# RWKV chunks of a two-layer trunk: products spread over four 64x64 parts of TensorE, two elementwise steps moved to GpSimd

## The chip, the core and the metric

One core of a Trainium2 chip runs the whole program. The metric is device time in microseconds, the median of several runs. All numbers below are of one profiled execution unless a median is named.

## The reference, cut to what matters

Two layers run one after the other. Each has a feed-forward part, a token mixer (attention, a convolution and an RWKV-7 recurrence, merged by an output projection) and a second feed-forward part. Only the RWKV part is touched:

```python
def wkv7_step(S, inp):
    r, w, k, v, kk, a = inp
    sk = jnp.einsum('bhvk,bhk->bhv', S, -kk)
    S = S * w[:, :, None, :] + sk[..., None] * (kk * a)[:, :, None, :] + v[..., None] * k[:, :, None, :]
    return S, jnp.einsum('bhvk,bhk->bhv', S, r)
...
    s_fin, o = lax.scan(wkv7_step, s0.astype(f32), xs)
    o = layer_norm(o, hv(p['rw_ln_w']), hv(p['rw_ln_b']), GN_EPS)
    o = o + jnp.sum(r * k * p['rw_rk'].astype(f32), axis=-1, keepdims=True) * v
```

There are 512 prompt tokens, 4 heads and 64 columns per head. The second summand of the last line is the "bonus".

## The kernel before

The program is written by hand as one instruction stream per engine; semaphores join the streams, and each engine runs in the order in which its code is written. So a wait at the head of a stream holds everything behind it. TensorE (PE) multiplies, VectorE (DVE) and ScalarE (ACT) read PSUM, GpSimd (POOL) does a few copies, SyncE (SP) issues the DMAs.

The scan over 512 tokens is done in 8 chunks of 64 tokens. Heads lie in pairs: `m` is the pair, `h` one of the two halves of the partitions (`HEADS`, 0 to 63 and 64 to 127). Each product is a 64x64 weight block against 64 or 128 moving columns in full f32. The code's one `pe.matmul` of f32 operands is two LDWEIGHTS and two MATMUL rows in the trace (where the code has 16 products, the rows read x32). Below, **product** means one `pe.matmul`. Weights that lie in partitions `h` and a result that goes to partitions `h` use one of the two diagonal 64x64 parts of the array; the other two parts are unused here.

The stage has these steps, in each layer:

- *Stack and mats* (`pe_rw_stack`, `pe_rw_mats`): per-chunk transposes of the decayed keys and values, and the triangular matrices `mats`, masked by DVE (L2288 to L2293).
- *Inverse* (`pe_rw_chunks`, loop over `n`, 6 levels): a triangular 64x64 inverse per chunk and head is doubled level by level. Each level n = 1 to 4 has 32 products y (L2174), a mask by DVE (L2297), 32 products dx and 32 products dxT per layer's two pairs (L2191, L2194), and four additions by DVE (L2311, L2312). Level 0 is a start, level 5 has no dx. Between masks and additions DVE also does one tile of `dve_merged_lo` (L2452), the low part of the merged attention output, and after level 0 it does `dve_bonus_in` (L2274, L2276).
- *wu* (L2203): 32 products with 128 moving columns, copied out half by ACT (L2260) and half by DVE (L2317).
- *Trans* (L2211 to L2214): for each pair, chunk and half four products in a row, 128 in all; DVE adds the results (L2322, L2323), ACT copies `hh` (L2264).
- *Recurrence* (loop over `c`): per chunk 4 products for the next state (L2228) that DVE completes (L2329), and 12 products for the outputs (L2236 to L2238): one with the state, two with data of the chunk alone.
- *Output* (`act_rw_chunks` L2268, then `pe_rw_out`): ACT copies the outputs when all are done, and the normalisation and the output projection follow. SP loads the projection's weights from the third tile on after the semaphore `o_mm` (in `sp_mixer`).

In the output step PE waits for the bonus product (`bonus_in`) and, at its first projection unit, for the low parts (`ml_ready`).

Of the kernel before, what the change touches and what calls it, by code (L numbers as in the profile page):

```python
# [59 lines left out]
def constants():  # L60
# [37 lines left out]
    for b in (0, 64):  # L98
        for o in (0, 8):
# [23 lines left out]
                  "bonus_in", "g_centered", "oc_ready", "merged_ready"),  # L123
    "act_stage": ("c_act", "state_rows", "lora_act", "gates_ready", "w_ready", "osquared", "oroot"),
    "pool_stage": ("qz_ready",),
# [21 lines left out]
    "act_step": 15, "akv_mm": 2, "akv_out": 2, "bonus_mm": 1, "bonus_used": 1, "cg_sig": 1, "cmean": 1, "cmp_mid": 2, "cmp_out": 2, "cmp_sum": 1,  # L147
    "conv_in": 32, "conv_state_out": 1, "conv_state_t": 1, "croot": 2, "csq": 2, "cum_ready": 2, "cvar": 2, "de_ready": 5,
    "decayed": 2, "dm_ready": 3, "do_ready": 4, "dp_ready": 3, "dpt_out": 4, "dpt_ready": 3, "ds_ready": 3,
    "dve_step": 210, "dx_mm": 10, "fa_out": 8, "fb_mm": 8, "gD_in": 16, "gmean": 1, "groot": 2, "gsq": 2, "gvar": 2,  # L150
# [3 lines left out]
    "p_exp": 26, "p_used": 22, "pe_in": 64, "pool_step": 5, "pt_a": 26, "pt_ready": 26, "pv_ready": 26,  # L154
# [4 lines left out]
    "vpage_in": 288, "wc_in": 128, "win_ready": 2, "wkv_st": 64, "wu_mm": 2, "wu_out": 1, "wu_out_d": 1, "wwin_in": 32,  # L159
    "x_cos": 6, "x_ready": 12, "xc_a": 2, "xc_d": 2, "xc_p": 4, "xc_t": 2, "y_masked": 12, "y_mm": 12,   # L160
# [18 lines left out]
def trunk(nc, a, o):  # L179
    es = ExitStack()  # L180
    with es:
# [1965 lines left out]
        def pe_rw_mats(pe, T, m, first=0, last=2):  # L2147
            for n in range(first, last):
# [5 lines left out]
                for c in range(NCH):  # L2154
                    for h in HEADS:
                        ins = pe.matmul(ps[h, 4 + 2 * n + c // 4, col(c % 4, P)], v[h, m, c, :],
                                        ar[h, m, c].rearrange("p s t -> p (s t)"), start=True, stop=True)
                ins.then_inc(S("mat_mm"), 1)

        def pe_rw_chunks(pe, T):  # L2160
# [4 lines left out]
            for n in range(6):  # L2165
                for m in range(2):
                    if n == 0:
                        pe.wait_ge(S("mats_ready"), at("mats_ready", 2 * m + 1))
                        pe.wait_ge(S("stack_out"), at("stack_out", 5 + m))
                    else:  # L2170
                        pe.wait_ge(S("x_ready"), at("x_ready", 2 * (n - 1) + m + 1))
                    for c in range(NCH):
                        for h in HEADS:
                            ins = pe.matmul(ps[h, m, col(c)], mats[h, m, 0, c, :],  # L2174
                                            ident[h, h] if n == 0 else xi[h, m, c, :], start=True, stop=True)
                    ins.then_inc(S("y_mm"), 1)
                if n == 0:
                    pe.wait_ge(S("mats_ready"), at("mats_ready", 4))
                    pe.wait_ge(S("stack_out"), at("stack_out", 8))
                    for m in range(2):  # L2180
                        for c in range(NCH):
                            for h in HEADS:
                                ins = pe.matmul(ps[h, 6 + m, col(c)], mats[h, m, 2, c, :], vst_[h, m, c, :],
                                                start=True, stop=True)
                        ins.then_inc(S("akv_mm"), 1)
                    continue
                for m in range(2):
                    pe.wait_ge(S("y_masked"), at("y_masked", 2 * n + m + 1))
                    for c in range(NCH if n < 5 else 0):
                        for h in HEADS:  # L2190
                            pe.matmul(ps[h, 2 + m, col(c)], xT[h, m, c, :], yy[h, m, c, :], start=True, stop=True)  # L2191
                    for c in range(NCH):
                        for h in HEADS:
                            ins = pe.matmul(ps[h, 4 + m, col(c)], yy[h, m, c, :], xT[h, m, c, :], start=True,  # L2194
                                            stop=True)
                    ins.then_inc(S("dx_mm"), 1)

            for m in range(2):
                pe.wait_ge(S("akv_out"), at("akv_out", m + 1))
                pe.wait_ge(S("x_ready"), at("x_ready", 11 + m))  # L2200
                for c in range(NCH):
                    for h in HEADS:
                        ins = pe.matmul(ps[h, 2 * m + c // 4, col(c % 4, P)], xT[h, m, c, :],  # L2203
                                        ag[h, m, c].rearrange("p s n -> p (s n)"), start=True, stop=True)
                ins.then_inc(S("wu_mm"), 1)
            for m in range(2):
                bg, bh_, br = ((4, 5, 6), (7, 0, 1))[m]
                pe.wait_ge(S(("wu_out", "wu_out_d")[m]), at(("wu_out", "wu_out_d")[m], 1))
                for c in range(NCH):
                    for g, h in enumerate(HEADS):  # L2210
                        pe.matmul(ps[h, bg, col(c)], wu[h, m, c, 0, :], bst[h, m, c, :], start=True, stop=True)  # L2211
                        pe.matmul(ps[h, bh_, col(c)], bst[h, m, c, :], wu[h, m, c, 1, :], start=True, stop=False)
                        pe.matmul(ps[h, bh_, col(c)], kst[h, m, c, :], vst_[h, m, c, :], start=False, stop=True)
                        ins = pe.matmul(ps[h, br, col(c)], wu[h, m, c, 0, :], mats[h, m, 1, c, :], start=True,  # L2214
                                        stop=True)
                ins.then_inc(S("trans_mm"), 1)
# [4 lines left out]
            for c in range(NCH):  # L2221
                for m in range(2):
                    if c == 1:
                        pe.wait_ge(S("hh_out"), at("hh_out", m + 1))
                    if c:
                        pe.wait_ge(S("st_ready"), at("st_ready", 2 * c - 1 + m))
                        for h in HEADS:
                            ins = pe.matmul(ps[h, 2 + m, col(c)], gT[h, m, c, :], state(h, m, c), start=True, stop=True)  # L2228
                        ins.then_inc(S("st_mm"), 1)
                for m in range(2):  # L2230
                    bo = (4, 7)[m]
                    if c == 0:
                        pe.wait_ge(S("st_ready"), at("st_ready", m + 1))
                    for h in HEADS:
                        if c:
                            pe.matmul(ps[h, bo, col(c)], state(h, m, c), rwt[h, m, c, :], start=True, stop=False)  # L2236
                        pe.matmul(ps[h, bo, col(c)], wu[h, m, c, 1, :], mats[h, m, 1, c, :], start=c == 0, stop=False)
                        ins = pe.matmul(ps[h, bo, col(c)], vst_[h, m, c, :], mats[h, m, 3, c, :], start=False, stop=True)  # L2238
                    if c == NCH - 1:
                        ins.then_inc(S("o_mm"), 1)  # L2240
# [4 lines left out]
        def act_rw_chunks(act, T, link):  # L2245
            for m in range(2):
                for n, dst in enumerate((bst[:, m], kst[:, m], vst_[:, m], ag[:, m, :, 0, :])):
                    act.wait_ge(S("stack_t"), at("stack_t", 4 * m + n + 1))
                    act.activation(dst, ps[:, n, :].rearrange("p (c n) -> p c n", c=NCH), ACT.Copy)\
                        .then_inc(S("stack_out"), 1)  # L2250
            for m in range(2):
# [465 lines left out]
```

## Time and profile before

| | us |
|---|---|
| runs before | 2555.91, 2562.18, 2558.03 (median 2558.03) |
| the profiled execution's own time | 2553.32 |
| its span, first to last instruction | 2551.6 |
| PE busy in the span | 2438.2 (96%) |
| DVE busy | 1367.3 (54%) |
| ACT busy | 881.6 (35%) |
| POOL busy | 28.5 (1%) |

The chunk stage of the first layer stands at about 750 to 815 us of the span and that of the second at about 2008 to 2073 us. A MATMUL's busy time in the profile includes the time until its result is written, so that PE can read as busy while its products start far apart: the start times of successive rows give the rate.

### The profile page before, as it was taken

To read this page: it belongs to the slowest core of one execution; us is meant where nothing else is said; L and a number is where in the kernel's file an instruction comes from. 1 tells how busy PE (TensorE), PEld (TensorE's weight loads), DVE (VectorE), ACT (ScalarE), POOL (GpSimd) and SP (SyncE) were. 2 spreads that over 40 slices of the span, in tenths; PEclk is the share of its full clock that TensorE was granted. 3 is DMA by queue.
4 is the path that set the end of the run, shared out by engine and by line. 5 is a ranking of instruction groups with operands and counts; after the bars stand their busy time and mean duration, and the time that the engine had idled before them with its cause. 6 is when DMAs were issued, how large, how long until landed. Compare 5 with 4: busy or idle time off the path is not lost.

```text
span 2551.6 us, 54356 instructions
## 1 busy us (share of the span) xinstructions
PE 2438.2 (96%) x23419; PEld 2318.4 (91%) x23419; DVE 1367.3 (54%) x2025; ACT 881.6 (35%) x1540; POOL 28.5 (1%) x34
## 2 busy tenths in 40 slices
PE   8999999998989899999999999999998888999998
PEld 7999999996678899999999999999866788999997
DVE  4444326867876754442364442279667766544423
ACT  5222224226731442322242322241476224322222
POOL 0000000010000000000000000000100000000000
PEclk9999999998999999999999999999989999999999
DMA  3333233513020223333323332353311111333332
GB/s 121 91 90 90 88 94 96 121 48 102 8 75 19 73 83 90 91 91 94 90 73 91 91 94 86 92 127 95 75 45 41 42 39 54 105 90 90 91 93 73
DMA packets 407030, 206.97 MB, mean 81 GB/s; under 512 B 51748, under 2 KB 403790, under 8 KB 406784
## 3 DMA queue, kind: packets, MB, share of 16 engines
q1 hardware_dynamic: 406864, 204.55, 28.2%
q8 instruction: 130, 2.13, 0.4%
q14 instruction: 36, 0.29, 0.0%
HBM read 197.86 MB, written 11.30 MB: 82 GB/s over the span
## 4 chain that ended last, share of the span: by engine, by line
PE 84%; DVE 11%; ACT 3%; issue 1%; DMA 0%; SPq 0%; DVEq 0%; ACTq 0%
PE ps L569 22%; PE ps L572 22%; PE ps L570 21%; PE ps L330 2%; PE ps L331 2%; PE ps L332 2%; PE ps L293 2%; PE ps L366 1%; DVE wks L1578 1%; PE ps L1452 1%; PE ps L1470 1%; PE ps L1507 1%; PE ps L2144 1%; DVE wks L2048 1%; PE ps L2191 1%
## 5 line engine op out<-in xcount | busy, mean ns | idle before, releaser
L569 PE MATMUL ps<-xnH,wH 128*128 128x260 f32 x3232 | 845.5, 283 | 8.3 <-DVE wL L557 4.9
L570 PE MATMUL ps<-xnL,wH 128*128 128x260 f32 x3232 | 840.7, 282 | 0.0
L572 PE MATMUL ps<-xnH,wL 128*128 128x260 f32 x3232 | 650.2, 283 | 0.0
L569 PEld LDWEIGHTS ps<-xnH,wH 128*128 128x128 f32 x3232 | 609.3, 189 | 11.7 <-ACT rstd L410 5.9
L570 PEld LDWEIGHTS ps<-xnL,wH 128*128 128x128 f32 x3232 | 607.3, 188 | 0.2
L557 DVE TENSOR_TENSOR wL<-nat,wH 128x1024 fp32r<-128x1024 f32 (+1 forms) x336 | 390.1, 1182 | 401.1 <-ACT wH L553 400.0
L572 PEld LDWEIGHTS ps<-xnH,wL 128*128 128x128 f32 x3232 | 497.5, 188 | 0.0
L553 ACT ACTIVATE wH<-nat 128x1024 fp32r<-128x1024 f32 (+1 forms) x336 | 343.2, 1024 | 431.2 <-DMA nat<-in_ffn_down 196.5
L569 PE MATMUL ps<-actH,wH 128*128 128x260 f32 x1296 | 338.7, 283 | 0.0
L570 PE MATMUL ps<-actL,wH 128*128 128x260 f32 x1296 | 338.7, 283 | 0.0
L572 PE MATMUL ps<-actH,wL 128*128 128x260 f32 x1296 | 261.0, 282 | 0.0
L570 PEld LDWEIGHTS ps<-actL,wH 128*128 128x128 f32 x1296 | 244.2, 188 | 0.0
L569 PEld LDWEIGHTS ps<-actH,wH 128*128 128x128 f32 x1296 | 243.8, 188 | 0.1
L632 ACT ACTIVATE actH<-sg 128x520 f32 (+1 forms) x88 | 56.3, 639 | 489.5 <-DVE sg L654 489.5
L572 PEld LDWEIGHTS ps<-actH,wL 128*128 128x128 f32 x1296 | 199.7, 188 | 0.0
L650 DVE TENSOR_TENSOR ps<-ps,rstd 128x520 f32<-128x520 f32 x88 | 62.2, 707 | 222.9 <-PE ps L572 222.9
L644 DVE TENSOR_TENSOR sg<-ps,rstd 128x520 f32<-128x520 f32 x88 | 61.5, 699 | 213.2 <-PE ps L572 213.0
L330 PE MATMUL ps<-xnH,wH 128*128 128x260 f32 x288 | 99.3, 345 | 17.0 <-DVE xnL L493 15.3
L658 DVE TENSOR_TENSOR actL<-sg,actH 128x520 f32 (+1 forms) x88 | 61.7, 701 | 79.9 <-ACT actH L632 79.9
L629 ACT ACTIVATE sg<-sg 128x520 f32<-128x520 f32 x88 | 56.2, 639 | 132.9 <-DVE sg L644 132.9
L1519 ACT ACTIVATE big<-ps,wks 128x31 f32<-128x31 f32 (+4 forms) x192 | 83.2, 455 | 34.4 <-DVE wks L1580 34.4
L1104 DVE SCALAR_TENSOR_TENSOR big<-big,vec 128x512 f32<-128x512 f32 x120 | 85.8, 779 | 0.0
(381 smaller groups left out, 3236.3 us busy)
## 6 DMA issues: line engine op xcount, KB each, us to landing
nat<-in_ffn_gate SPq DMA_DIRECT2D x88, 512.0 KB, 3.7
nat<-in_ffn_up SPq DMA_DIRECT2D x88, 512.0 KB, 3.7
nat<-in_ffn_down SPq DMA_DIRECT2D x64, 512.0 KB, 4.1
nat<-in_w_in SPq DMA_DIRECT2D x36, 512.0 KB, 3.7
nat<-in_ffn_down SPq DMA_DIRECT2D x32, 384.0 KB, 3.4
nat<-in_w_out SPq DMA_DIRECT2D x48, 128.0 KB, 2.8
big<-in_cmp_w SPq DMA_DIRECT2D x16, 256.0 KB, 5.8
nat<-in_w_in SPq DMA_DIRECT2D x16, 256.0 KB, 3.1
```

Source lines behind the costliest of these rows:

```text
L330: pe.matmul(out, wH[:, slot(u), k, :], xh, start=first, stop=False)
L553: act.activation(wH[:, slot(u), 0:nk, :], nat[:, slot(u), 0:nk, :], ACT.Copy).then_inc(S("hi_ready"), 1)
L557: dve.tensor_tensor(wL[:, slot(u), 0:nk, :], nat[:, slot(u), 0:nk, :], wH[:, slot(u), 0:nk, :].bitcast(F32), ALU.subtract).then_inc(S("lo_ ...
L569: pe.matmul(out, wH[:, slot(u), k, :], x[:, t], start=first and k == 0, stop=False)
L570: pe.matmul(out, wH[:, slot(u), k, :], xl[:, k0 + k, t], start=False, stop=False)
L572: ins = pe.matmul(ps[:, bank + h, 0:HALF], wL[:, slot(u), k, :], x[:, half(h)], start=False, stop=last and k == nk - 1)
L632: act.activation(dst, sg[:, c:c + 1, :], ACT.Copy).then_inc(S("ah_ready"), 1)
L644: dve.tensor_tensor(halves(sg[:, c, :]), pair(4 * c), halves(rstd[:, :]), ALU.mult)\
L650: dve.tensor_tensor(pair(4 * c + 2), pair(4 * c + 2), halves(rstd[:, :]), ALU.mult)\
L658: dve.tensor_tensor(lo, sg[:, c:c + 1, :], hi.bitcast(F32), ALU.subtract).then_inc(S("gu_used"), 1)
L1104: dve.scalar_tensor_tensor(out=cT[:, t, 0:SEQ], in0=x, scalar=w, in1=cT[:, t, 0:SEQ], op0=ALU.mult, op1=ALU.add).then_inc(S("tap"), 1)
L1519: ins = act.activation(prob[:, u % 2, g, c:c + nk], ps[:, 2 * (u % 2) + g, c:c + nk], ACT.Exp, scale=SCALE, bias=negm[:, n:n + 1], accum_o ...
```

## The change

A helper `far(m)` swaps the two partition halves for pair m = 1. Matrices of pair 1 (`bst`, `kst`, `vst_`, `mats`, `xi`, `wu`) now lie in the other half than its keys, `xT` and `yy`, so the products of pair 1 use the two off-diagonal parts of the array, and the loops alternate the pairs. The inverse's levels run over halves `q` of the chunks (both pairs together); dx and dxT have only the 32 columns that a level alters. `xT` of pair 1 is brought to its half by two extra products with 512 columns. The sums of the outputs that need no state are taken out of the recurrence and opened once per PSUM bank, ahead of it. The bonus product and six low parts move from DVE to POOL.

```diff
+        def far(m):
+            return HEADS[::-1] if m else HEADS
+        def part(v, q):
+            return v[:, :, 4 * q:4 * q + 4, :]
+        def level_cols(v, n, side):
+            return v.rearrange("p (x s w) -> p x s w", s=2, w=1 << n)[:, :, side, :]
...
-                    for h in HEADS:
-                        ins = pe.matmul(ps[h, n, col(c)], v[h, c, :], ident[h, h], start=True, stop=True)
+                    for h, f in zip(HEADS, far(m) if n < 3 else HEADS):
+                        ins = pe.matmul(ps[f, n, col(c)], v[h, c, :], ident[h, h], start=True, stop=True)
...
+            for h, f in zip(HEADS, far(1)):
+                ins = pe.matmul(ps[h, 4, :], ident[f, f], mats[f, 1, 0].rearrange("p c n -> p (c n)"), start=True,
+                                stop=True)
+            ins.then_inc(S("y_mm"), 1)
...
+            for n in range(1, 6):
+                for q in range(2):
+                    pe.wait_ge(S("x_ready"), at("x_ready", 2 if n == 1 else 2 * (n - 1) + q + 1))
+                    for c in range(4 * q, 4 * q + 4):
+                        for m in range(2):
+                            for h, f in zip(HEADS, far(m)):
+                                ins = pe.matmul(ps[h, 2 * q + m, col(c % 4)], mats[f, m, 0, c, :], xi[f, m, c, :], start=True,
+                                                stop=True)
                     ins.then_inc(S("y_mm"), 1)
+                for q in range(2):
+                    pe.wait_ge(S("y_masked"), at("y_masked", 2 * n + q + 1))
...
+                    for c in range(4 * q, 4 * q + 4) if n < 5 else ():
+                        for m in range(2):
+                            for h, f in zip(HEADS, far(m)):
+                                pe.matmul(ps[f, 2 * q + m, col(c % 4, CH // 2)], xT[h, m, c, :], level_cols(yy[h, m, c, :], n, 0),
+                                          start=True, stop=True)
+                    for c in range(4 * q, 4 * q + 4):
+                        for m in range(2):
+                            for h in HEADS:
+                                ins = pe.matmul(ps[h, 4 + 2 * q + m, col(c % 4, CH // 2)], yy[h, m, c, :],
+                                                level_cols(xT[h, m, c, :], n, 1), start=True, stop=True)
+                    ins.then_inc(S("dx_mm"), 1)
...
+            pe.wait_ge(S("wu_out"), at("wu_out", 1))
+            pe.wait_ge(S("wu_out_d"), at("wu_out_d", 1))
...
+            for c in range(NCH):
+                for n in range(2):
                     for m in range(2):
+                        for h, f in zip(HEADS, far(m)):
+                            w, x = ((wu[f, m, c, 1, :], mats[f, m, 1, c, :]), (vst_[f, m, c, :], mats[f, m, 3, c, :]))[n]
+                            ins = pe.matmul(ps[h, 2 + m, col(c)], w, x, start=c == 0 and n == 0, stop=n == 1,
+                                            skip_group_check=True)
+            ins.then_inc(S("o_mm"), 1)
...
+                    for h in HEADS:
+                        ins = pe.matmul(ps[h, 2 + m, col(c)], state(h, m, c), rwt[h, m, c, :], start=False, stop=True,
+                                        skip_group_check=True)
+            ins.then_inc(S("o_mm"), 1)
...
+        def pool_bonus_in(pool, T, link):
+            pool.wait_ge(S("decayed"), at("decayed", 2))
+            link(pool.tensor_tensor(bb, xm[:, 0:2, :], xm[:, 2:4, :], ALU.mult))
             for n in range(2):
+                ins = pool.tensor_scalar(bb[:, n, :], bb[:, n, :], vec[:, V_RK + n:V_RK + n + 1], None, ALU.mult)
...
+        def pool_merged_lo(pool):
+            for c in range(KE):
+                pool.wait_ge(S("mh_ready"), at("mh_ready", c + 1))
+                pool.tensor_tensor(mL[:, c, :], merged[:, c, :], mH[c].bitcast(F32), ALU.subtract)\
+                    .then_inc(S("ml_ready"), 1)
...
+                    if n < 5:
+                        link(dve.tensor_tensor(x0, x0, dx, ALU.add))
+                    dve.tensor_tensor(xT1, xT1, dxT, ALU.add).then_inc(S("x_ready"), 1)
```

How the order on the engines changes is shown at three places. First PE, from level 0 of the inverse into level 1 (`fT` holds `mats`, `mix` holds `xi`, `xT`, `yy`), before:

```order
L2174 MATMUL ps<-cst,fT 64x64 x32
L2183 MATMUL ps<-mix,fT 64x64 x32
L2174 MATMUL ps<-mix,fT 64x64 x32
L2191 MATMUL ps<-mix 64x64 x16
L2194 MATMUL ps<-mix 64x64 x16
L2191 MATMUL ps<-mix 64x64 x16
L2194 MATMUL ps<-mix 64x64 x16
L2174 MATMUL ps<-mix,fT 64x64 x32
```

And now, the same place:

```order
L2182 MATMUL ps<-cst,fT 64x64 x32
L2185 MATMUL ps<-fT,cst 64x512 x2
L2193 MATMUL ps<-mix,fT 64x64 x32
L2202 MATMUL ps<-mix,fT 64x64 x32
L2212 MATMUL ps<-mix 64x32 x16
L2217 MATMUL ps<-mix 64x32 x16
L2212 MATMUL ps<-mix 64x32 x16
L2217 MATMUL ps<-mix 64x32 x16
L2202 MATMUL ps<-mix,fT 64x64 x32
```

The number of products of a level is the same; dx (L2212) and dxT (L2217) have 32 columns in place of 64, and the two 512-column products are new. Second PE in one step of the recurrence (`big` holds states and `wu`), before:

```order
L2228 MATMUL ps<-big 64x64 x4
L2236 MATMUL ps<-big 64x64
L2237 MATMUL ps<-fT,big 64x64
L2238 MATMUL ps<-fT,mix 64x64
L2236 MATMUL ps<-big 64x64
L2237 MATMUL ps<-fT,big 64x64
L2238 MATMUL ps<-fT,mix 64x64
```

And now, the last rows ahead of the recurrence and its first two steps:

```order
L2252 MATMUL ps<-fT,big 64x64 x4
L2252 MATMUL ps<-fT,mix 64x64 x4
L2266 MATMUL ps<-big 64x64 x4
L2270 MATMUL ps<-big 64x64 x4
L2266 MATMUL ps<-big 64x64 x4
L2270 MATMUL ps<-big 64x64 x4
```

The products with `fT` have left the recurrence and stand ahead of it, so a step has 8 products in place of 16. Third POOL, one piece of the difference:

```order
 L1654 COPY wks<-mix 64x8x4 x2
 L1654 COPY wks<-mid 64x8x4 x2
+L2307 TENSOR_TENSOR big<-mix 128x1040
+L2309 TENSOR_SCALAR big<-big,vec 128x520 x2
+L2316 TENSOR_TENSOR mL<-merged,mHa 128x520 x4
+L2316 TENSOR_TENSOR mL<-merged,mHb 128x520 x2
```

The nine instructions of the bonus and the low parts stand at the end of each layer's POOL stream, behind work that is long done by then.

## Rows read from the trace of the kernel before

**Rows 1.** The page: busy time, share of the span and instructions of each engine.

```profile
PE 2438.2 (96%) x23419; PEld 2318.4 (91%) x23419; DVE 1367.3 (54%) x2025; ACT 881.6 (35%) x1540; POOL 28.5 (1%) x34
```

**Rows 2.** Stretches: start:end, length, busy of PE, PEld, DVE, ACT, POOL, clock, DMA.

```profile
764.43:792.92 28.49, 25.42 (x833) 24.77 (x833) 21.10 (x33) 3.94 (x7) 0.00 (x0) 1.00 0.01 4
...
796.43:808.15 11.72, 10.45 (x288) 10.32 (x285) 3.97 (x5) 1.19 (x2) 0.00 (x0) 1.00 0.01 3
808.15:814.30 6.15, 6.15 (x215) 6.15 (x213) 2.56 (x15) 0.00 (x0) 0.00 (x0) 1.00 0.03 5
...
712.00:727.00 15.00, 11.29 (x201) 9.03 (x199) 12.82 (x23) 7.16 (x13) 0.00 (x0) 0.89 0.41 115
```

**Rows 3.** PE in order of time, level 1: start, length, instruction, [idle before <-releaser].

```profile
764.43 1.15 PE L2191 MATMUL ps<-mix 64*64 64x64 f32 x32 [1.62 <-DVE mix L2297]
...
766.35 1.10 PE L2191 MATMUL ps<-mix 64*64 64x64 f32 x32
767.28 1.10 PE L2194 MATMUL ps<-mix 64*64 64x64 f32 x32
...
769.89 1.15 PE L2174 MATMUL ps<-mix,fT 64*64 64x64 f32 x32 [0.58 <-DVE mix L2312]
```

**Rows 4.** PE in order of time: narrow column tiles of the decode steps, and wu.

```profile
701.47 0.43 PE L1715 MATMUL ps<-wks 128*32 128x15 f32 x16
...
736.63 0.64 PE L1745 MATMUL ps<-mix,wks 128*32 128x128 f32 x16
...
792.92 3.71 PE L2203 MATMUL ps<-mid,mix 64*64 64x128 f32 x64 [0.76 <-DVE mix L2312]
```

**Rows 5.** PE groups by line and shape in two stretches: busy us, mean ns.

```profile
L1715 PE MATMUL ps<-wks 128*32 128x15 f32 x16 | 0.4, 185 | 0.0
...
L1745 PE MATMUL ps<-mix,wks 128*32 128x128 f32 x16 | 0.6, 279 | 0.0
```

**Rows 6.** DVE in order of time, from the masks of `mats` to level 1.

```profile
756.07 0.69 DVE L2292 TENSOR_TENSOR mix<-fT,cst 128x512 f32<-128x512 f32 x1
...
757.52 1.29 DVE L2288 TENSOR_TENSOR fT<-ps,cst 128x512 f32<-128x512 f32 x2
...
761.38 1.23 DVE L2274 TENSOR_TENSOR big<-mix 128x1040 f32<-128x1040 f32 x1
762.65 0.89 DVE L2276 TENSOR_SCALAR big<-big,vec 128x520 f32<-128x520 f32 x2
763.68 1.29 DVE L2297 TENSOR_TENSOR mix<-ps,cst 128x512 f32<-128x512 f32 x2
```

**Rows 7.** DVE groups by line and shape in levels and recurrence: busy us, mean ns.

```profile
L2311 DVE TENSOR_TENSOR mix<-mix,ps 128x512 f32<-128x512 f32 x8 | 5.5, 687 | 4.5 <-PE ps L2194 4.5
...
L2329 DVE TENSOR_TENSOR big<-ps,big 128x64 f32<-128x64 f32 x14 | 2.5, 219 | 4.3 <-PE ps L2228 4.3
```

**Rows 8.** DVE in order of time: wu, trans, first and last addition pair of the recurrence.

```profile
796.73 1.23 DVE L2317 COPY big<-ps 128x1024 f32<-128x1024 f32 x1 [2.04 <-PE ps L2203]
801.41 0.69 DVE L2322 TENSOR_TENSOR big<-big,ps 128x512 f32<-128x512 f32 x1 [3.45 <-PE ps L2214]
...
806.01 0.69 DVE L2322 TENSOR_TENSOR big<-big,ps 128x512 f32<-128x512 f32 x1 [3.19 <-PE ps L2214]
...
808.15 0.36 DVE L2329 TENSOR_TENSOR big<-ps,big 128x64 f32<-128x64 f32 x2 [0.74 <-PE ps L2228]
...
813.84 0.36 DVE L2329 TENSOR_TENSOR big<-ps,big 128x64 f32<-128x64 f32 x2 [0.58 <-PE ps L2228]
```

**Rows 9.** POOL, and DVE beside it, in order of time (561.5 to 566 us).

```profile
561.87 1.29 POOL L1062 TENSOR_TENSOR sq<-mix,big 128x520 f32<-128x520 f32 x1 [1.51 <-DVE mid L1053]
...
563.10 1.06 POOL L1321 COPY wks<-mix 128x512 f32<-128x512 f32 x1
...
563.96 0.77 DVE L1053 TENSOR_TENSOR mid<-mid,sq 128x520 f32<-128x520 f32 x1
...
565.80 0.70 DVE L1053 TENSOR_TENSOR mid<-mid,sq 128x520 f32<-128x520 f32 x1
```

More of the change, by code:

```diff
@@ new lines, in pe_rw_chunks @@
+            pe.wait_ge(S("x_ready"), at("x_ready", 12))
+            for c in range(NCH):
+                for m in range(2):
+                    for h, f in zip(HEADS, far(m)):
+                        ins = pe.matmul(ps[f, 2 * m + c // 4, col(c % 4, P)], xT[h, m, c, :],
+                                        ag[h, m, c].rearrange("p s n -> p (s n)"), start=True, stop=True)
+            ins.then_inc(S("wu_mm"), 1)
+            pe.wait_ge(S("wu_out"), at("wu_out", 1))
+            pe.wait_ge(S("wu_out_d"), at("wu_out_d", 1))
@@ new lines, in pe_rw_chunks @@
+            for c in range(NCH):
+                for m in range(2):
+                    bg, bh_, br = ((4, 5, 6), (7, 0, 1))[m]
+                    for h, f in zip(HEADS, far(m)):
+                        pe.matmul(ps[h, bg, col(c)], wu[f, m, c, 0, :], bst[f, m, c, :], start=True, stop=True)
+                for m in range(2):
+                    bg, bh_, br = ((4, 5, 6), (7, 0, 1))[m]
+                    for h, f in zip(HEADS, far(m)):
+                        ins = pe.matmul(ps[h, br, col(c)], wu[f, m, c, 0, :], mats[f, m, 1, c, :], start=True, stop=True)
@@ new lines, in pe_rw_chunks @@
+            ins.then_inc(S("trans_mm"), 1)
+            for c in range(NCH):
+                for n in range(2):
+                    for m in range(2):
+                        for h, f in zip(HEADS, far(m)):
+                            w, x = ((bst[f, m, c, :], wu[f, m, c, 1, :]), (kst[f, m, c, :], vst_[f, m, c, :]))[n]
+                            ins = pe.matmul(ps[h, (5, 0)[m], col(c)], w, x, start=n == 0, stop=n == 1)
+            ins.then_inc(S("trans_mm"), 1)
+            for c in range(NCH):
+                for n in range(2):
+                    for m in range(2):
+                        for h, f in zip(HEADS, far(m)):
+                            w, x = ((wu[f, m, c, 1, :], mats[f, m, 1, c, :]), (vst_[f, m, c, :], mats[f, m, 3, c, :]))[n]
+                            ins = pe.matmul(ps[h, 2 + m, col(c)], w, x, start=c == 0 and n == 0, stop=n == 1,
+                                            skip_group_check=True)
@@ L2218, in state @@
+            ins.then_inc(S("o_mm"), 1)
             def state(h, m, c):
                 return hh[h, m, 0, :] if c == 1 else st[h, m, c - 1, :]
-            for c in range(NCH):
+            pe.wait_ge(S("o_mm"), at("o_mm", 1))
+            for c in range(1, NCH):
                 for m in range(2):
@@ new lines, in dve_rw_chunks @@
+            dve.wait_ge(S("y_mm"), at("y_mm", 3))
+            link(dve.tensor_tensor(xT[:, 1], ps[:, 4, :].rearrange("p (c n) -> p c n", c=NCH),
+                                   bc4(cst[:, C_LT1:C_LT1 + HD], NCH), ALU.mult))
+            link(dve.tensor_tensor(xT[:, 1], xT[:, 1], bc4(i2, NCH), ALU.add))
+            for n in range(1, 6):
+                mask = levels(n).unsqueeze(1).unsqueeze(1).broadcast_to((P, 2, 4, HD))
+                for q in range(2):
+                    dve.wait_ge(S("y_mm"), at("y_mm", 2 * n + q + 2))
+                    y = ps[:, 2 * q:2 * q + 2, 0:256].rearrange("p m (c n) -> p m c n", c=4)
+                    dve.tensor_tensor(part(yy, q), y, mask, ALU.mult).then_inc(S("y_masked"), 1)
+                for q in range(2):
+                    dve.wait_ge(S("dx_mm"), at("dx_mm", 2 * (n - 1) + q + 1))
+                    dx, dxT = (ps[:, b + 2 * q:b + 2 * q + 2, 0:128].rearrange("p m (x w) -> p m x w", w=1 << n)
+                               for b in (0, 4))
+                    x0, xT1 = (part(v, q).rearrange("p m c n -> p m (c n)")
+                               .rearrange("p m (x s w) -> p m x s w", s=2, w=1 << n)[:, :, :, i, :]
+                               for i, v in enumerate((xi, xT)))
```

146 lines of the change are left out of this document (44 added, 102 removed).

## The prediction

> **What bounds the kernel now.** I read the busy times first, then the stretches of the chunk stage, then PE and DVE in order of time inside them. PE is busy for 96% of the span [rows 1], so the kernel as a whole waits for PE; but the change touches only the chunk stage, about 2 x 60 us, and its worth is read there. Three views matter. In a level of the inverse, PE starts 16 products every 0.93 us (766.35 to 767.28, 32 rows for 16 products) and stands still for 0.58 us at the level's turn, until DVE's last addition [rows 3]. So a product costs 58.3 ns, and the level is PE's work plus DVE's turn. In trans DVE's two additions of the pairs stand 801.41 and 806.01: 64 products in 4.60 us, 72 ns each [rows 8]; PE is the limit and the order of four products on the same part in a row costs 14 ns each. In the recurrence PE is busy without a break (6.15 of 6.15 us [rows 2]) and the addition pairs come every 0.95 us (808.15 to 813.84, six steps [rows 8]); a step has 16 products, 16 x 58.3 = 0.93 us. So there too the products' rate decides, not the chain of states.
>
> **What a product costs when four parts work.** No row has four 64x64 parts at once. The nearest is L1745, whose weights go to four column groups of 32 over the same partitions: 16 MATMULs with 128 columns take 0.64 us and the last 0.28 of them is one MATMUL's own length [rows 4, 5], so they start (0.64 - 0.28) / 15 = 24 ns apart. wu, with two parts and the same 128 columns, has 64 MATMULs in 3.51 us to the next line, 55 ns apart [rows 4]. So twice the parts more than doubled the rate. Lower end for a 64-column product: 58.3 x 24 / 55 = 26 ns; upper end: 58.3, no gain. I take exactly half, 29 ns, since the row is near the lower end.
>
> **32 columns in place of 64.** dx and dxT halve their columns. L1715 has 15 columns and 32 columns of weights on two groups: (0.43 - 0.185) / 15 = 16 ns per MATMUL [rows 4, 5], 32 ns per group. That is far from proportional to 15 columns, so something that goes with the weights sets it. With 64 columns of weights this scales to about what a product costs already. Ends for dxT, which stays on the two diagonal parts: 32 and 58.3 ns; I take 58.3, no gain.
>
> **The sum, per layer.** From the trace of the first layer; the stretch repeats in the second.
>
> 1. *Up to the first dx.* DVE loses the bonus (761.38 to 763.68, 2.3 us [rows 6]), which sat between two steps of the chain. The two `xT` operations of pair 1 (from 756.07) move behind the next masks, whose products end only about 0.6 us later than DVE is then free: -0.6. POOL takes the bonus beside DVE: there one DVE operation with two SBUF inputs took 0.77 in place of 0.70 [rows 9]; few of them fall in the time, I take -0.4, with ends 0 and -1.2. Saved: 1.3.
> 2. *Levels 1 to 5*, 28.49 us from the first dx to wu [rows 2]. Now, per level, from dx on: dx of a half 16 x 29 = 0.47, dxT 0.93, both halves 2.80; result 0.17 later (1.10 - 0.93 [rows 3]); hand-off to DVE 0.1 (the wu row ends at 796.63, DVE starts at 796.73 [rows 4, 8]); two additions of 256 elements; next mask 0.69; hand-off 0.1. An addition of 256 elements lies between 0.22 (64) and 0.69 (512) [rows 7]; on the line between, 0.42. Sum 4.70. Four of these and a last level of 1.87 + 0.17 + 0.1 + 0.42 + 0.1 = 2.66 make 21.5. The low parts are no longer on DVE, and POOL does them in 6 x 1.3 us [rows 9] some 30 us ahead of their use, behind a bonus of about 5 us. Saved: 7.0.
> 3. *wu*: 1.75 (half of 3.51) + 0.2 + 0.1 + copy 1.23 [rows 8] + 0.1 = 3.4 against 3.51, since both copies are now awaited, where pair 0 went ahead before. Saved: 0.1.
> 4. *Trans*, 11.72 us from its first product to the first addition of the recurrence [rows 2]. Now 64 + 64 products and, moved here from the recurrence, 64 more: 192 x 29 = 5.6; result and wait for it 0.27; two state products with result and hand-off 0.39. DVE's four operations (2.9 us from the first 64 products on) and ACT's copies fit beside. 6.3. Saved: 5.4.
> 5. *Recurrence*: eight products per step take 0.47, so the chain of states decides: addition 0.22 [rows 7], hand-off 0.1, two products with result 0.29, hand-off 0.1, 0.71 in place of 0.95. Six steps, saved 1.4; ends 0 and 2.1.
> 6. *After it*: the same work waits for the same signals; the projection's weights are asked for at the end of the recurrence, so they move with it. 0. If they came later than now, ACT would wait for them.
>
> 1.3 + 7.0 + 0.1 + 5.4 + 1.4 = 15.2 per layer, 30.4 for two. The profiled execution took 2553.3 us; 2553.3 - 30.4 = 2522.9. The median of the runs stands 4.7 above it, so I forecast 2527.6, say **2527 us**. A measurement here tells 0.3%, 7.7 us, from no change.
>
> **The rivals.**
>
> *The rate of starts, not the parts.* The 24 ns of L1745 could be the shortest distance at which PE starts MATMULs with wide loads. Then a product of two MATMULs costs 48 ns. Between 29 and 58.3 ns each ns is worth 0.41 us per layer (from the next rival), so 15.2 - 7.8 = 7.4 per layer is left: 2543 us. Against it: the 16 ns of L1715. Chance 0.06. The Trainium skill, TensorE: Matmul & The Clock Gate, section "Wait — 56ns, not 53.3ns?", says that starts never stand closer than about 25 ns however few the columns; by it the sum would be near this rival's. The trace disagrees with it at L1715 (16 ns).
>
> *No gain from four parts.* Products stay at 58.3. A level is then 3.73 + 0.27 + 0.84 + 0.1 + 0.93 = 5.9, wu 5.1, trans 11.9: 1.3 + 2.3 - 1.6 - 0.2 + 1.4 = 3.2 per layer, 2552 us, no change that can be measured. For it: no row shows row halves and column halves at once. Chance 0.07.
>
> *Slower: loads wait for the neighbour.* Two parts over the same partitions share a row half. If a load there had to wait until the other part's MATMUL has streamed, load and stream would take turns, 58 + 58 ns per MATMUL in each row half, 117 ns per product. The change puts 544 products per layer on four parts (32 + 160 + 128 + 32 + 192): 544 x (117 - 58.3) = 32 us lost, less 3.2, twice: 2615 us. It decides from 58.3 + 3.2 / 0.544 = 64 ns per product on. Against it: PE 96% and its loads 91% busy at the same time [rows 1], and four column groups at 24 ns. Chance 0.04. The Trainium skill, the same page, section "The mechanism", says that a load overlaps a running MATMUL only where the row group differs, which speaks against this change. The trace disagrees: loads of the whole array run beside MATMULs of the whole array in most of the span [rows 1].
>
> *The clock falls.* Where PE was busy for 11.29 of 15 us the granted clock was 0.89 [rows 2]; in the chunk stage it was 1.00. A level will now have PE's products in 3.7 of 4.7 us. If a third of the stage's 27 us of products ran at 1.2 in place of 2.4 GHz, 9 us per layer go: 2545 us. Chance 0.05.
>
> **How the numbers follow.** Forecast 0.78, then 0.06, 0.07, 0.04, 0.05. The unknown prices alone reach from 2514 (dxT at 32 ns saves 0.8 more in each of four levels, 26 ns per product another 1.3, the recurrence 0.7) to 2540 (additions at 0.69, recurrence unchanged). With the first and last rival the range is 2514 to 2545; no gain and the slower case are left out. Faster by over 0.3% (below 2550.4): 0.78 + 0.06 + 0.05 and a part of no gain, 0.91. Same 0.05. Slower 0.04.
>
> **What would show it.** y's 16 products of a half start within 0.47 us, and so dx; dxT's within 0.93. Levels repeat every 4.7 us, and DVE's additions, not PE, release the next level. 192 products between wu's copies and the recurrence take 5.6 us. The recurrence steps at 0.7 us with PE waiting for DVE. POOL's nine operations end long before the projection; DVE's next to them are not above 0.8 us. I am wrong if products on four parts start over 40 ns apart, if levels need over 5.5 us, if the clock leaves 1.00 between 757 and 800 us, or if the output step is longer than before by what the chunks gave.

## The result, and the profile after

The changed kernel takes 2551.9 us (median of 7 runs) against 2561.5 us (7 runs of before): ratio 0.9946, 95% interval 0.9927 to 0.9965, that is 9 to 19 us less; the two medians themselves lie 9.6 us apart. The forecast was 30.4 us less. The profiled execution took 2548.3 us, span 2546.5.

Runs of one kernel differ with their mean granted clock (the changed kernel's from 0.979 to 0.987), so they are best compared at one clock. At 0.986, three runs of the changed kernel average 2542.9 us and sixteen of before 2559.4, 16.5 us less; at every clock from 0.981 to 0.987 the difference is 16.2 to 18.4 us. (These are all runs on record of which the clock is known, the repeats of the changed kernel and the runs of before beside the experiments included.) The changed kernel's clock was lower as a rule, 0.983 in the middle against 0.986, and that takes part of the gain out of the medians. Why it was lower stays open.

On the page, the busy row and the chain's shares of the changed kernel, to lay beside [rows 1], and last the chain's shares of before:

```profile
PE 2421.0 (95%) x23427; PEld 2292.7 (90%) x23427; DVE 1350.1 (53%) x2007; ACT 881.3 (35%) x1540; POOL 55.3 (2%) x52
...
PE 84%; DVE 11%; ACT 3%; issue 2%; DMA 0%; DVEq 0%; SPq 0%; ACTq 0%
```

```profile
PE 84%; DVE 11%; ACT 3%; issue 1%; DMA 0%; SPq 0%; DVEq 0%; ACTq 0%
```

PE is busy for 17 us less with almost the same number of instructions, DVE lost 17 us, POOL gained 27. The share of "issue" in the chain, time in which an engine waits for nothing that the profile shows, went from 1% to 2%. The stage of the chunks by stretches, with the columns of [rows 2]:

```profile
755.50:771.38 15.88, 11.98 (x393) 11.00 (x389) 14.37 (x23) 5.38 (x11) 6.77 (x4) 1.00 0.18 52
771.38:795.36 23.98, 19.38 (x833) 18.03 (x833) 13.33 (x28) 2.77 (x5) 6.63 (x6) 1.00 0.02 5
795.36:798.84 3.48, 1.97 (x65) 1.76 (x65) 2.46 (x3) 1.02 (x1) 0.00 (x0) 1.00 0.02 5
798.84:808.17 9.33, 6.79 (x398) 6.41 (x400) 2.66 (x4) 1.08 (x2) 0.00 (x0) 1.00 0.02 5
808.17:812.49 4.32, 4.27 (x105) 3.53 (x101) 2.48 (x14) 0.01 (x1) 0.00 (x0) 1.00 0.02 4
```

| step | before, us | after, us | saved | forecast |
|---|---|---|---|---|
| second stack to the first dx | 15.43 | 15.88 | -0.45 | 1.3 |
| levels | 28.49 | 23.98 | 4.5 | 7.0 |
| wu | 3.51 | 3.48 | 0.0 | 0.1 |
| trans, to the first addition of the recurrence | 11.72 | 9.33 | 2.4 | 5.4 |
| recurrence, to the first output copy | 6.15 | 4.32 | 1.8 | 1.4 |
| sum of a layer | 65.30 | 56.99 | 8.3 | 15.2 |

The second layer takes 57.04 us, so the stage gives 16.6 us in two layers, as much as the runs of like clock show for the whole. PE in order of time in the changed kernel: level 1, the first row of each later level, what ended PE's waits between them, and wu (start, length, instruction, idle before):

```profile
771.38 0.67 PE L2212 MATMUL ps<-mix 64*64 64x32 f32 x32 [0.89 <-DVE mix L2348]
771.86 1.04 PE L2217 MATMUL ps<-mix 64*64 64x32 f32 x30
...
772.77 0.66 PE L2212 MATMUL ps<-mix 64*64 64x32 f32 x30
...
775.95 1.04 PE L2212 MATMUL ps<-mix 64*64 64x32 f32 x30
...
779.84 1.15 PE L2202 MATMUL ps<-mix,fT 64*64 64x64 f32 x60 [0.43 <-issue]
781.32 0.67 PE L2212 MATMUL ps<-mix 64*64 64x32 f32 x32 [0.33 <-DVE mix L2348]
...
783.57 0.60 PE L2212 MATMUL ps<-mix 64*64 64x32 f32 x26 [0.55 <-issue]
...
786.63 0.30 PE L2212 MATMUL ps<-mix 64*64 64x32 f32 x4
787.30 0.60 PE L2212 MATMUL ps<-mix 64*64 64x32 f32 x26 [0.36 <-issue]
...
791.30 1.15 PE L2202 MATMUL ps<-mix,fT 64*64 64x64 f32 x60 [0.97 <-issue]
792.78 2.06 PE L2217 MATMUL ps<-mix 64*64 64x32 f32 x64 [0.33 <-DVE mix L2348]
795.36 1.98 PE L2225 MATMUL ps<-mid,mix 64*64 64x128 f32 x64 [0.52 <-DVE mix L2358]
```

A half's dx, 16 products, takes 0.48 us (771.38 to 771.86), dxT 0.9: 30 and 57 ns a product, about as forecast. Level 1 takes 4.57 us, a little under the forecast 4.70. But then four times PE stands still with no wait to blame, 2.3 us together, and levels 2 to 4 take 5.37, 5.31 and 6.15 us. The chain of waits from 798.8 on shows the same in trans, and larger (start, length, what):

```profile
800.93 1.00 PE ps L2245 x67
801.93 1.11 issue
803.05 1.09 PE ps L2245 x59
...
804.20 0.94 PE ps L2252 x65
805.14 1.36 issue
806.50 1.18 PE ps L2252 x61
```

Between 803.05 and 806.50 PE starts 128 MATMULs in 1.9 us, 15 ns apart, and then waits 1.36. The DMA view of trans has one queue at work, that of the instructions (the GB/s line is in 40 slices of 0.23 us):

```profile
GB/s 0 0 0 0 0 0 70 0 0 0 0 0 0 0 0 0 0 0 0 0 0 0 70 0 0 0 0 0 0 0 0 0 0 0 0 0 0 0 70 0
...
q8 instruction: 3, 0.05, 2.1%
```

Three packets with 0.05 MB together are 16 KB each, and they come 3.7 us apart (slices 7, 23, 39). PE goes on 2.3 to 2.8 us after the start of each of the first two (800.2 and 804.0; 803.05 and 806.50). Last, in the stretch where step 1 lost time, four small DVE operations of the kernel before, the same in the changed kernel, and POOL of the changed kernel:

```profile
749.28 1.01 DVE L1889 SCALAR_TENSOR_TENSOR merged<-wks,vec 128x8 f32<-128x8 f32 x4
```

```profile
755.77 3.21 DVE L1889 SCALAR_TENSOR_TENSOR merged<-wks,vec 128x8 f32<-128x8 f32 x4
```

```profile
755.53 2.39 POOL L2307 TENSOR_TENSOR big<-mix 128x1040 f32<-128x1040 f32 x1 [158.76 <-DVEq L2129]
```

Four DVE operations on 8 elements last 3.21 us in place of 1.01 while POOL does the bonus; the first alone, at 2.17 us, ends with POOL's.

Of the 30.4 us forecast the stages give 16.6, so 13.8 are missing. The theory for them: four parts take instructions faster than they arrive, and POOL's bonus holds DVE. The rivals: the four parts themselves conflict, or another wait hides behind "issue".

### The profile page after: what moved, and what is told of

Read it like the earlier page. It is cut to its first block, busy times and chain, and to the rows that moved or that the text cites. A ratio compares the mean times of both kernels' runs of the same rounds, so it can differ in the third digit from the quotient of the medians.

```text
span 2546.5 us, 54372 instructions
## 1 busy us (share of the span) xinstructions
PE 2421.0 (95%) x23427; PEld 2292.7 (90%) x23427; DVE 1350.1 (53%) x2007; ACT 881.3 (35%) x1540; POOL 55.3 (2%) x52
## 4 chain that ended last, share of the span: by engine, by line
PE 84%; DVE 11%; ACT 3%; issue 2%; DMA 0%; DVEq 0%; SPq 0%; ACTq 0%
PE ps L569 22%; PE ps L572 22%; PE ps L570 22%; PE ps L330 2%; PE ps L331 2%; PE ps L332 2%; PE ps L293 2%; PE ps L366 2%; DVE wks L1578 1%; PE ps L1452 1%; PE ps L1470 1%; PE ps L1507 1%; PE ps L2217 1%; DVE wks L2048 1%; PE ps L1488 1%
```

## The experiments

Stage times are read in each kernel's own trace: the stage from the first product of the second stack to the first copy of the outputs.

**1. The four parts alone undone.**

```diff
         def far(m):
-            return HEADS[::-1] if m else HEADS
+            return HEADS
```

> The changed kernel, but every product stays on the two parts of the array that the kernel before used (the helper that crosses the heads of the second pair of heads returns them uncrossed). Stage meant below: from the first product of the second stack to the first copy of the outputs, 57.0 us in layer 1 of the changed kernel (755.50 to 812.49). Theory (instruction supply): products come no faster than one in about 54 ns for long, four parts do one in 29 ns and then stand idle, two parts do one in 58 ns: undoing the four parts costs little, +1 to +4 us per layer, and the idle stretches of PE that the profile puts down to issue (1.1 and 1.4 us in the products of the transitions, 0.4 to 1.0 us in each level) are gone or under 0.3 us. Rival (the four parts are worth what the rate says: 512 products at 29 ns less): +10 to +15 us per layer.

The stage takes 63.6 us in both layers, 6.6 more than with four parts; the run's ratio to before is 0.9995 (0.9975 to 1.0014). Levels and trans of this kernel:

```profile
769.87:795.86 25.99, 25.39 (x837) 24.73 (x833) 13.87 (x28) 3.95 (x7) 7.50 (x6) 1.00 0.02 5
...
801.03:812.98 11.95, 11.87 (x398) 11.76 (x400) 2.66 (x5) 1.09 (x2) 0.00 (x0) 1.00 0.02 4
```

PE has hardly a gap left (11.87 busy of 11.95), and the stops without a wait are gone, as the theory said: on two parts the products themselves fill the time. The size, 6.6, lies between both expectations. The levels lost 2.0 where their 288 products would give 8.3 at 29 ns each, trans 2.6 where 192 would give 5.6, and wu 1.7. So the rate of the parts is real, and more than half of it is lost in levels and trans. The theory's own size, at most 4, was too small; wu, whose 32 products are one burst, got nearly all of its rate.

**2. GpSimd later.**

```diff
-            pool.wait_ge(S("decayed"), at("decayed", 2))
+            pool.wait_ge(S("y_masked"), at("y_masked", 4))
             link(pool.tensor_tensor(bb, xm[:, 0:2, :], xm[:, 2:4, :], ALU.mult))
```

> The changed kernel, but GpSimd's bonus and low parts start only when the masks of level 1 are made, not right after the second decay. Theory (GpSimd's operation with two inputs holds VectorE's tiny operation on the gates' inputs, 3.21 us for four instead of 1.01): the four take 1.0 to 1.1 us again, and the time from the first product of the second stack to the first product of dx falls from 15.9 to about 13.8 us, 2 us per layer, 4 us in all. Rival (the tiny operation was late for another reason, or the first products wait for something else): no change within 0.5 us there. Second rival (the hold moves along): VectorE's masks and adds of levels 1 to 3 beside GpSimd's two-input work take 0.2 us or more longer each and give the 2 us back.

The four tiny operations take 1.01 us again, and the first dx comes 13.68 us after the first product of the second stack, 2.2 earlier:

```profile
756.05 1.01 DVE L1889 SCALAR_TENSOR_TENSOR merged<-wks,vec 128x8 f32<-128x8 f32 x4
```

The stage takes 54.0 and 55.0 us: 3.0 and 2.1 less than in the changed kernel. The hold is shown. It did not move along: beside POOL's late operation (770.08 to 772.50) DVE's masks take 0.68 us and its additions 0.42, as in the changed kernel; each of them reads one of its inputs from PSUM. The whole took 2538.2 us, ratio 0.9933 (0.9903 to 0.9963), an interval that overlaps the changed kernel's; the traces show the gain, the whole alone does not.

**3. Fewer instructions for as many columns.**

```diff
-                        pe.matmul(ps[h, bg, col(c)], wu[f, m, c, 0, :], bst[f, m, c, :], start=True, stop=True)
...
-                        ins = pe.matmul(ps[h, br, col(c)], wu[f, m, c, 0, :], mats[f, m, 1, c, :], start=True, stop=True)
+                        ins = pe.matmul(ps[h, 4 + 2 * m + c // 4, col(c % 4, P)], wu[f, m, c, 0, :], gr[f, :, m, c, :],
+                                        start=True, stop=True)
```

> The changed kernel, but the two products of the transitions that have the same stationary side (64 columns each) become one of 128 columns, so that as many columns pass with 32 products less per layer (128 instructions of TensorE less). Theory (instruction supply, 54 ns per product): from the first product of the transitions to the first add of the recurrence 9.33 falls by 1.4 to 1.8 us. Rival (the idle 1.1 and 1.4 us are conflicts of the four parts or of the sums in PSUM): as many columns pass, so it stays within 0.3 us.

From its first product to the first addition of the recurrence, trans took 8.18 and 8.85 us in the two layers where the changed kernel has 9.33 and 9.40, so 1.15 and 0.55 less: the theory's 1.4 to 1.8 is missed, the rival's 0.3 too. The changed kernel's own layers reach from 9.06 to 9.95 in its other traces (experiments 6 and 8), so the second layer says little. Over all layers in which the clock stayed at 1.00 in trans, the middle is 8.9 us with these products merged (eight layers of experiments 3, 6, 7 and 8) and 9.4 without (nine): about 0.5 us. Two stops stay in trans after the merging (0.77 and 1.09 us between starts in layer 1); that the supply comes in whole blocks would explain why 32 products fewer save so little, but this is argued. In layer 2 the recurrence took 5.13 us in place of 4.32. That is the clock and not the edit: over it the granted clock was 0.67, with 0.50 for 3.4 us from 2060.88 on. The run as a whole (0.9949, 0.9926 to 0.9973) can't tell it from the changed kernel.

**4. 256 products more, of 64 and of 128 columns.** The edit, ahead of the local outputs; the second kernel has `ag[f, m, c]` with 128 columns as the moving side:

```diff
+            for r in range(8):
+                for c in range(NCH):
+                    for m in range(2):
+                        for h, f in zip(HEADS, far(m)):
+                            pe.matmul(ps[h, 2 + m, col(c)], vst_[f, m, c, :], mats[f, m, 3, c, :], start=True, stop=True)
```

> The changed kernel with 256 more products per layer ahead of the local outputs (each 64 columns, on all four parts in turn, no wait among them; their sums are overwritten). Theory (instruction supply): +13 to +14.5 us per layer, 54 ns for each, in bursts of about 64 products at 29 ns each and idle times of some 1.6 us between. Rival (the rate of the four parts, 29 ns for each, with the idle times seen so far due to something that these products don't have): +7.5 us per layer, without idle times.

> The changed kernel with 256 more products per layer ahead of the local outputs as in the run before with that number, but each of 128 columns instead of 64, so that twice the columns pass for the same number of instructions. Theory (instruction supply, one block of 64 products in 3.5 to 3.7 us): +13.8 to +15 us per layer, as with half the columns, and the idle stretches of 1.6 to 1.9 us between blocks shrink to under 0.4 us, for the block itself now takes 3.5 us. Rival (the idle stretches belong to the array or to PSUM and come with the columns or the products): 256 times 54 ns for the columns and idle stretches of 1.6 us for every 64 products, +20 us per layer.

With 64 columns the stage grew by 13.8 and 13.9 us (70.8 and 71.0). PE there, in order of time, and the instruction queue over four such bursts:

```profile
799.94 2.09 PE L2251 MATMUL ps<-fT,mix 64*64 64x64 f32 x128 [1.36 <-issue]
803.67 2.09 PE L2251 MATMUL ps<-fT,mix 64*64 64x64 f32 x128 [1.64 <-issue]
807.12 2.09 PE L2251 MATMUL ps<-fT,mix 64*64 64x64 f32 x128 [1.36 <-issue]
810.85 1.09 PE L2251 MATMUL ps<-fT,mix 64*64 64x64 f32 x59 [1.64 <-issue]
```

```profile
q8 instruction: 4, 0.07, 1.7%
```

Every burst has exactly 128 MATMULs, with their loads 256 instructions, and one 16 KB packet belongs to each. A block comes every 3.45 to 3.73 us, 54 to 58 ns per product. With 128 columns, in the second layer, where the clock stayed at 1.00:

```profile
2084.00 12.20 PE L2251 MATMUL ps<-mid,mix 64*64 64x128 f32 x419 [0.16 <-issue]
```

419 MATMULs stand in one row, 29 ns each; the stage took 72.0 us, 14.9 more than in the changed kernel. Twice the columns cost 1 us. The single starts are 27 ns apart on average and still pause for about 0.2 us after every 128, where the theory allowed 0.4. (In the first layer the clock was 0.50 for 20 us, and it took 77.2.) The rival's +20 us did not come. The gaps belong to the number of instructions, not to columns, parts or PSUM. This experiment decides it for trans. (The whole took 1.0062 of before, 1.0040 to 1.0085, with 64 columns and 1.0055, 1.0036 to 1.0074, with 128.)

**5. What in POOL's operation holds DVE.**

```diff
-            link(pool.tensor_tensor(bb, xm[:, 0:2, :], xm[:, 2:4, :], ALU.mult))
+            link(pool.tensor_scalar(bb, xm[:, 0:2, :], 2.0, None, ALU.mult))
```

> The changed kernel, but GpSimd's first operation on the bonus has one input instead of two (it multiplies by a constant; the factor of the second input is left out of the bonus). It starts at the same place. Theory (it is the second input that holds VectorE's tiny operations, which read two tiles of SBUF themselves): the four tiny operations take 1.0 to 1.3 us, as they do when GpSimd is idle, and the first product of dx comes 13.7 to 14.2 us after the first product of the second stack. Rival (any work of GpSimd at that place holds them): 3.2 us for the four and 15.9 us, as in the changed kernel.

```profile
756.29 1.63 DVE L1889 SCALAR_TENSOR_TENSOR merged<-wks,vec 128x8 f32<-128x8 f32 x4
```

It ran once. 1.63 us for the four, first dx after 14.38 us, in both layers: between the two expectations, nearer to the first. POOL's operation ran 756.06 to 758.91 and the first DVE operation was held for some 0.6 us (0.84 in place of 0.23), not until its end. So a second input makes the hold long; one input holds a little too.

**6. Both edits, and the clock.**

> The changed kernel with both edits of the runs before: GpSimd's bonus and low parts start when the masks of level 1 are made, and the two products of the transitions with one stationary side are one. Theory (both causes are real and lie in different parts of the stage): from the first product of the second stack to the first copy of the outputs 57.0 falls by 3.0 to 5.0 us per layer, 6 to 10 us of the whole time, and the kernel is faster than the changed one beside it by 0.25 to 0.4 per cent. Rival (what one gives the other takes, for GpSimd's late work then lies beside the transitions): no more than 3 us per layer.

> The changed kernel as it is, on the same chip as the runs beside it, to compare them with. Both theories expect 57.0 us again for the stage, with idle stretches of PE at the same instructions, and a ratio to the kernel before of 0.993 to 0.997.

The changed kernel came out as before: 2546.3 us, 0.9937 (0.9913 to 0.9962), stage 57.4 and 57.5. Both edits together gave 2554.2 us, 0.9951 (0.9921 to 0.9982), with runs from 2532.4 to 2570.1: the theory missed. In its trace the stage took 55.1 us in layer 1 and 64.9 in layer 2. PE's stretches in layer 2 (length, busy, granted clock, DMA):

```profile
2017.10:2020.50 3.40, 1.58 (x89) 1.00 0.60 172
2020.50:2061.50 41.00, 38.69 (x956) 0.50 0.01 3
2061.50:2070.00 8.50, 7.50 (x348) 1.00 0.01 4
```

After a stretch in which PE was busy for 1.58 of 3.40 us the granted clock was 0.50, 1.2 GHz, for 41 us: dxT's MATMULs started 53 ns apart and not 29, and layer 2 took 9.8 us more than layer 1. But layer 1 has the same stretch ahead of its first dx (764.87 to 768.27, PE busy for 1.58 of 3.40 us), and the clock stayed at 1.00 for the levels. So the idle time stood before the fall and did not bring it each time. The kernel of experiment 5 had such a fall in its second layer too, 41 us from 2020.61. In 8 of the 12 runs the mean clock was below 0.978, and in 3 of the 10 of experiment 2; the changed kernel's lowest in 19 runs was 0.979. With the clock at 0.987 or more both edits took 2532.4 to 2532.6 us, experiment 2 alone 2532.3 to 2536.3, before 2554.3 to 2558.4. So the merged products add nothing to experiment 2 that these runs can tell, and what both edits lost is lost at a low clock.

**7. PE kept at work in its gaps.** Both edits, and two wide products that nobody reads, after the products with the values and after level 1's first products; the control has one column in place of 384:

```diff
+            pe.matmul(ps[:, 5, 0:384], ident, vst_[:, 0].rearrange("p c n -> p (c n)")[:, 0:384], start=True, stop=True)
```

> The kernel with both edits (GpSimd late, products of one stationary side merged) and two wide products more per layer that nobody reads, of 384 columns on the whole array, in the two gaps ahead of the first dx in which TensorE waits for VectorE: after the products with the values, and after the first products of level 1. They take about 0.64 us each and the gaps are 0.9 us. Theory (in the run of both edits the clock fell for 41 us in the levels of layer 2 because TensorE had been idle for about half of the 3.4 us before; half of its runs lost 10 to 30 us so): no fall in the levels, granted clock of at least 0.981 in ten of twelve runs, median 2530 to 2541 us, ratio to the kernel before 0.990 to 0.993, stage 54 to 55.5 us. Rival (the clock falls by chance, or because of the fast bursts): clocks of 0.966 to 0.978 in half of the runs and a median near 2554 us, as without the wide products.

> The control of the run beside it: the same two products more per layer in the same places, with as many instructions, but of one column, so that TensorE stays idle in the gaps. Theory (idle time ahead of the levels lets the clock fall): as the run of both edits without them, some of the runs at a clock below 0.978, median 2545 to 2556 us. Rival (the two instructions more shift the blocks of instructions, and that alone helps): the same as the run beside it.

The first dx stands at 769.1 in the filled kernel's first layer and at 769.7 in the control's. The stretch ahead of it and the levels, filled, and then the control:

```profile
765.66:769.08 3.42, 3.32 (x97) 1.00 0.52 150
769.08:790.00 20.92, 17.26 (x784) 1.00 0.04 12
```

```profile
766.26:769.67 3.41, 2.23 (x94) 1.00 0.68 182
769.67:810.70 41.03, 38.71 (x956) 0.50 0.01 3
```

The filled kernel kept its clock, the control lost it. But the control's second layer kept it too, after a stretch with PE busy for 2.22 of 3.41 us, so one pair of layers proves nothing. The stage took 53.6 and 54.8 us filled, 66.0 and 54.1 in the control. None of the filled kernel's 8 runs had a mean clock below 0.978, 5 of the control's 12 did, and none of the six filled runs of experiment 8. The medians, 2543.8 and 2543.2 us, don't tell the two apart and miss the expected numbers, and 0.981 or more came in six of eight filled runs, not in ten of twelve; what differs is the upper end, 2552.4 against 2560.1 us. So the mean clocks speak for the filling; the medians show no gain from it, and why a fall comes in one execution and not in the next stays open.

**8. The filled kernel beside the changed one.**

> The kernel with GpSimd late, merged products and the two wide products, once more, now on one chip with the changed kernel beside it. Theory (2.2 us of the hold, about 1 us of instructions and some of the falls of the clock are got back per layer): its median is 3 to 9 us under that of the changed kernel beside it, stage 53.5 to 55 us against 57 to 57.5. Rival (what the stage gives is lost in the clock): medians within 2 us, though the stage is shorter.

> The changed kernel as it is, beside the run above on the same chip. Both theories expect 57 to 57.5 us for the stage and a ratio of 0.993 to 0.997 to the kernel before.

2539.9 us, 0.9908 (0.9886 to 0.9929) of before, against 2546.2 us, 0.9929 (0.9905 to 0.9953), with stages of 54.6 and 56.4 against 57.8 and 57.4. That is 6.3 us less by the medians, as expected; all but one of its six runs lie below the median of the other. The second layer's 56.4 is above the expected 55; there the clock was 0.50 for 3.4 us in the recurrence. Its ratio is the lowest found, but its interval overlaps that of the changed kernel, and that of experiment 2, whose one edit gave a stage as short (54.0 and 55.0). Its six clocks were 0.983 to 0.985.

## Why the prediction was wrong, step by step

- **Step 1, up to the first dx: the sign was wrong, by the price of POOL beside DVE.** "There one DVE operation with two SBUF inputs took 0.77 in place of 0.70" [rows 9] gave the price, and "-0.4, with ends 0 and -1.2" was too little at either end. In that row POOL was doing a COPY, with one input (563.10 to 564.16); the operation that moved has two. The first tiny operation was held for 1.94 us by it, the four for 2.2, and they stand on the path. Without POOL's term the sum of the step is 2.3 - 0.6 = 1.7, and experiment 2, which took the hold away, measured 1.75. The Trainium skill, SBUF — State Buffer, section "SBUF: two separate sides", says that a VectorE operation with two SBUF inputs and a GpSimd operation that reads SBUF exclude each other for the whole instruction. The changed kernel's trace agrees (the first tiny operation ends 0.02 us after POOL's), experiment 5 does not: there the hold ended 1.8 us before POOL's operation did.
- **Step 2, levels, and step 4, trans: one assumption missed.** The price of a product, 29 ns on four parts and 58 for dxT, the additions at 0.42 and the hand-offs came out, and so did the levels that no stop falls into (4.57 against 4.70 in the first, 2.58 against 2.66 in the last); "192 x 29 = 5.6" and the other levels did not, for a rate in a burst was taken as a lasting one. The instructions' supply gives 54 to 58 ns per product for long. The two gaps in trans are 2.5 of the 3.0 us missing, and experiment 4 shows the mechanism there and its size. The four gaps in the levels come to 2.3 us where 2.5 are missing, but that is no exact account: during the last of them, 0.97 us, DVE's addition ran until 791.11, 0.2 us before PE went on, and a fifth, shorter stop (no start for 0.36 us ahead of 776.39) is hidden inside the row at 775.95. That it is the supply in the levels too is read from the places: from 776.39 to 779.84, 783.57, 787.30 and 791.30 PE starts 128 MATMULs each time. Counted from the program's first MATMUL each of these five is 96 past a multiple of 128, and so is every such stop in the levels of layer 1 in the traces of experiments 2 to 8. The filled kernel has four MATMULs more ahead of them; its stops keep the count and so fall four MATMULs earlier in the levels' work. The number of the levels' own instructions was not changed by any experiment. The levels' time moves with the stops, too: experiments 3 and 4 left the levels' instructions alone, and their levels took 22.7 to 23.7 us in place of 24.0.
- **The rivals.** By the stage the rate of starts (48 ns, 7.4 us per layer) is nearest to the 8.3 measured, by the median "no gain" (2552 us); both by luck, for neither reason holds. The limit is not a distance of starts: starts stand 15 ns apart on average in bursts. Nor do products stay at 58.3 ns, as "no gain" has it: bursts run at 29, and experiment 1 costs 6.6 us per layer; but for long the supply gives hardly more than that. Loads that wait for the neighbour are refuted by the bursts. The clock fell in the levels in some traces of the changed kernel (6.8 us at a clock of 0.50 in those of experiments 6 and 8), not in the one read above; long falls came only in versions with a further edit.
- **The range.** Added up as named, the unknown prices reach from about 2517 to 2535, not from 2514 to 2540; the measured 2551.9 lies above either. Neither of the two failed steps had an end inside the range that allowed for it.
- **Steps 3, 5 and 6** held: wu 3.48 against 3.4; a recurrence step takes 0.66 us against 0.71; from the first output copy to the first product of L357 in the part behind it is 60.7 us against 60.9 in layer 1 (62.6 in layer 2, with a clock of 0.50 for 3.4 us in it).
- **The supply could have been read before.** On two parts a block of 64 products takes 64 x 58.3 = 3.73 us, just what a block needs to arrive: nothing showed as idle. The queue of the instructions was on the page, and was not asked for its rhythm. The Trainium skill, Runtime: NRT & Kernel Launch, section "Instruction fetch mechanics", tells of blocks of 16 KiB, 256 instructions, each fetched while the one before it is executed, at a cost that is mostly hidden. The traces agree on the block and disagree on the cost: 1.4 to 1.6 us in every 3.6 of experiment 4.

## What to carry to other kernels

Before forecasting what a faster instruction gives, work out how many instructions per microsecond it will ask for, and find that rate held over several hundred instructions in a trace; a short burst proves nothing. Then wider instructions gain where faster ones don't (in experiment 4, 128 columns passed for nearly the price of 64), though 32 products fewer in trans saved only about 0.5 us. Work moved to POOL needs a look at what DVE does in that very place, and time taken from a stage in which PE waits needs a look at PE's clock afterwards.

## What the chip showed unexpectedly

- PE's instructions came in blocks of 256 at one per 3.45 to 3.73 us: with starts 15 ns apart PE stood still for 1.4 to 1.6 us after every 128 MATMULs, with starts 27 ns apart it paused for about 0.2.
- A DVE operation of 0.23 us lasted 2.17 us beside a two-input operation of POOL, and 0.84 us beside a one-input one.
- The granted clock fell to 0.50 for 41 us after a stretch in which PE had been busy for 1.58 of 3.40 us, though PE was then busy for 38.7 of the 41; after an equal stretch in the layer before it stayed at 1.00. The layers with such a fall took 10 to 13 us longer than the other layer of the same execution.
